# Later state-space output products and an earlier first tap on VectorE in a hybrid decoder layer

### What does this kernel compute?

```python
h = rmsnorm(x, g_pre_mix)
q, k, v, q_idx, k_idx, w_idx, u, g_att, g_ssm = split(h @ w_in)
y_att = attend(...)                      # the 256 best keys of each query, by an indexer's scores
...
_, xs = lax.associative_scan(combine, (a, bu), axis=1)
y = einsum('gcp,btgp->btgc', c, xs).real + d_skip * u
g = gelu(y); y_ssm = g * sigmoid(g @ w_glu + b_glu)
...
up = rmsnorm(x, g_pre_ffn) @ w_up                    # 1024 -> 2 x 4096
acc = conv_b + ext[:, 0:t] * conv_w[0] + ext[:, 1:t+1] * conv_w[1] + ext[:, 2:t+2] * conv_w[2]
a, b = split(acc)
f = (gelu(a) * b) @ w_down
```

### What does the change do?

In the first stage the output products of a batch stand at step 7 of the fifth third in place of step 3. In the last stage the order of VectorE's list for the first two feature pairs is another: the sum (4, 0) comes before the first weight splitting, the gated product of pair 0 after `low(1, 3)`, and the taps of pair 1 after `low(2, 3)`. The list of sums, from which semaphore counts are taken, follows. No operation is added or taken away.

```diff
-                if (j, k) == (4, 3):
+                if (j, k) == (4, 7):
                     y_products(b)
...
-    T_SUM = [(1, 0), (3, 0), (2, 0), (1, 1), (3, 1), (2, 1), (4, 0), (4, 1)]
+    T_SUM = [(1, 0), (3, 0), (2, 0), (1, 1), (3, 1), (4, 0), (2, 1), (4, 1)]
...
             turned_low(3, 1)
+            turned_sum(4, 0)
             low(1, 0, 1)
             turned_low(2, 0)
             turned_sum(2, 1)
...
             taps(0, 1)
             low(1, 3, 1)
+            finish(0)
             low(1, 4, 1)
-            turned_sum(4, 0)
             turned_sum(4, 1)
             low(1, 6, 1)
             turned_low(4, 0)
             combine(1, 3, 1, 0, 1, 3)
             turned_low(4, 1)
             combine(1, 4, 1, 1, 1, 2)
-            finish(0)
             low(2, 0, 0)
             add_parts(2, 0)
             low(2, 1, 0)
             combine(1, 5, 1, 0, 0, 1)
-            for o in range(2, 6):
-                low(2, o, 0)
+            low(2, 2, 0)
+            low(2, 3, 0)
             taps(1, 0)
+            low(2, 4, 0)
+            low(2, 5, 0)
             add_parts(3, 1)
```

### What does the profiler show before the change?

One profiled execution on the slowest core, in us unless ns is written; L12 is line 12 of the kernel. 1 busy time (PEld: TensorE's weight loads), 2 busy tenths in 40 slices (PEclk: granted clock), 3 DMA queues, 4 the chain that ended last, 5 costly groups with the idle time before them and its releaser, 6 DMA issues.

```text
span 2049.4 us, 36096 instructions
## 1 busy us (share of the span) xinstructions
PE 1958.9 (96%) x13731; PEld 1822.9 (89%) x13731; DVE 1485.8 (73%) x2587; ACT 793.6 (39%) x1286; POOL 307.7 (15%) x327
## 2 busy tenths in 40 slices
PE   5999999999988988999999999999999999999998
PEld 5969888899965676987989999999999999999998
DVE  5789988899747764427887777777777766666667
ACT  4343333332245652125654444444444441112123
POOL 0224333221334342130000000000000000000000
PEclk9999999999989999999999999999999999999999
DMA  6112222233231035422323232323232243432222
GB/s 160 56 40 77 87 65 81 74 99 104 80 101 36 1 125 184 144 103 94 114 63 93 62 92 62 92 62 92 62 92 62 72 144 105 143 108 90 89 94 83
DMA packets 186490, 183.72 MB, mean 90 GB/s; under 512 B 30618, under 2 KB 151866, under 8 KB 186242
## 3 DMA queue, kind: packets, MB, share of 16 engines
q1 hardware_dynamic: 185738, 180.12, 29.1%
q0 software_dynamic: 640, 2.10, 0.3%
HBM read 136.41 MB, written 44.86 MB: 88 GB/s over the span
## 4 chain that ended last, share of the span: by engine, by line
PE 45%; DVE 9%; ACT 3%; issue 2%; DVEq 0%; DMA 0%; SPq 0%; POOL 0%; ACTq 0%
PE ps L2990 22%; PE ps L59 21%; DVE f_acc L2763 2%; PE ps L3086 2%; DVE f_acc L2767 1%; ACT f_acc L2514 1%; ACT f_junk L2646 1%; DVE f_up L2778 1%; DVE f_z L2866 1%; PE ps L3024 1%; DVE f_z L2870 1%; DVE f_sums L2746 1%; DVE f_sums L2744 1%; DVE f_wst L2749 1%; ACT f_up L2558 0%
## 5 line engine op out<-in xcount | busy, mean ns | idle before, releaser
L1101 PE MATMUL ps<-g_hT_h,j_wh 128*128 128x344 f32 (+1 forms) x840 | 286.2, 341 | 6.5 <-ACT g_qiT L741 4.0
L2990 PE MATMUL ps<-g_xT_h,f_wh 128*128 128x258 f32 x992 | 283.1, 285 | 2.7 <-DVE f_wl L2758 0.3
L2990 PE MATMUL ps<-g_xT_l,f_wh 128*128 128x258 f32 x992 | 280.0, 282 | 0.0
L2990 PE MATMUL ps<-g_xT_h,f_wl 128*128 128x258 f32 x992 | 279.6, 282 | 0.0
L1101 PE MATMUL ps<-g_hT_h,j_wl 128*128 128x344 f32 (+1 forms) x840 | 269.5, 321 | 0.0
L1101 PE MATMUL ps<-g_hT_l,j_wh 128*128 128x344 f32 (+1 forms) x840 | 269.3, 321 | 0.0
L59 PE MATMUL ps<-f_gh,f_dwh 128*128 128x344 f32 x768 | 245.8, 320 | 1.6 <-DVE f_fT L2905 1.6
L59 PE MATMUL ps<-f_gl,f_dwh 128*128 128x344 f32 x768 | 245.4, 320 | 0.0
L59 PE MATMUL ps<-f_gh,f_dwl 128*128 128x344 f32 x768 | 245.1, 319 | 0.0
L2907 DVE TENSOR_TENSOR f_fT<-ps,f_fT 128x1032 f32<-128x1032 f32 x119 | 146.6, 1232 | 123.2 <-PE ps L59 123.2
L2990 PE MATMUL ps<-f_th,f_wh 128*128 128x258 f32 x744 | 211.4, 284 | 4.8 <-ACT f_up L2553 3.9
(11 more groups left out here) (473 smaller groups left out, 4256.7 us busy)
## 6 DMA issues: line engine op xcount, KB each, us to landing
f_wst<-in_w_up SPq DMA_DIRECT2D x64, 512.0 KB, 5.5
j_wst<-in_w_in SPq DMA_DIRECT2D x34, 512.0 KB, 4.6
d_prod<-f_acc SPq DMA_DIRECT2D x32, 516.0 KB, 3.4
f_gst<-d_prod SPq DMA_DIRECT2D x32, 516.0 KB, 5.7
f_dwst<-in_w_down SPq DMA_DIRECT2D x32, 512.0 KB, 4.1
d_gates<-j_ring SPq DMA_DIRECT2D x16, 516.0 KB, 3.0
m_gt<-d_gates SPq DMA_DIRECT2D x15, 516.0 KB, 4.8
a_k<-in_cache_k SPq DMA_DIRECT2D x16, 256.0 KB, 2.9
```

Of the source, the lines that this page charges most:

```text
L1101: mm = pe.matmul(ps[0:n, t % 2, 0:CH], w[:, s, k, 0:n], x[:, k, c * CH:(c + 1) * CH], start=(k == 0 and q == 0), stop=(k == KD - 1 and q = ...
L2990: mm = pe.matmul(ps[:, b + c, 0:HB], w[:, o, ks], x_[:, k, :], start=(o in (0, 1, 5) and k == 0 and n == 0), stop=(k == 3 and n == 2), ski ...
```

### What were the times without the change?

| | |
|---|---|
| median of 3 runs | 2051.26 us (2050.24 to 2052.92) |
| the profiled execution | 2051.07 us, span 2049.4 us |
| TensorE matmuls busy | 1958.9 us, 96% of the span |
| VectorE busy | 1485.8 us, 73% |
| ScalarE busy | 793.6 us, 39% |
| GpSimd busy | 307.7 us, 15% |
| mean granted TensorE clock | 0.983 |

### What was expected?

TensorE was taken to set the time, its few waits being for VectorE and ScalarE. About 9 us from the batches and some 2.4 us from the feature pairs made 11.4 us: 2039.9 us, range 2035 to 2046.

### What happened to the run time?

New time over old: 0.9936, so faster.

The changed kernel took 2035.74 us (median of 4 runs, 2035.22 to 2038.96) beside 2050.9 us before: a ratio of 0.9936, with a 95% interval of 0.9924 to 0.9948. That is 13.1 us less by the ratio (10.7 to 15.6) and 15.2 us by the medians. The profiled execution took 2035.6 us.

A forecast was written before the change was run, and what follows sets the result against it.

The forecast's parts named there:

- the main mechanism: State-space batches: TensorE waits 11.4 us for VectorE's states in seven of eight; four projection steps, 1.89 us, fill each wait.
- the sum of 11.4 us: Whole kernel: about 9 us from the state-space batches and some 2.4 us from the feature pairs, giving 2039.9 us.
- what one batch gains partly returns as the next one's wait: State-space batches: VectorE is late after two search passes, so not all 11.4 us of waits come back; about 9 us.
- The clock: State-space batches: the stretch with a 2.7 us wait got 0.95 clock; 0.05 of 35 us, 1.75 us, returns.
- The feature pairs: Last stage: next pair's sums start about 1.15 us sooner; the 3.9 us wait on GELU and evacuation loses some 2.4 us.
- what TensorE then does is bound by itself: Feature pairs: after the shortened GELU wait, TensorE's own work sets the time, so some 2.4 us goes.
- The way to slower: Seven batches: late GELU with 1.28 us table load holds next transposes, old waits stay; about 2060 us, slower 0.03.
- 0.8 was forecast: State-space batches: GELU needs 0.8 us after the products and should fit before the transpose 1.9 us later.

### Why was the prediction right, and which term was too small?

The time, 2035.74 us, came near the lower end of the 2035 to 2046 us that were forecast; the direction and the main mechanism, TensorE's waits for the states, held, and the sum of 11.4 us was too small beside 13.1 measured.

- **The main cause.** TensorE waited in seven of eight state-space batches for states that VectorE had not finished. Doing the output products four contraction steps later lets it do projection work meanwhile. With that move alone the kernel took 2038.34 us where, on the same chip, the kernel before took 2049.01, 10.2 us less by the ratio (6.8 to 13.5), and the waits fell from 11.4 to 1.8 us; with the whole change they fell to 2.6 us and the batches became 13.4 us shorter.
- **The step that failed: "what one batch gains partly returns as the next one's wait".** The prediction gave the batches 9 us, because VectorE starts every second batch late after two search passes; per pair of batches it counted 1.9 us and what VectorE's 1.9 to 3.5 us of idle time allows. How these make 9 it does not show. With nothing paid back its terms give 14.4 us: the seven waits (0.6, 2.7, 1.8, 2.7, 1.0, 2.4 and 0.2 us) lose at most the 1.89 us that four steps cover, 9.2 together, and the clock returns 1.75 us in each of the three stretches with long waits. Next to nothing was paid back: the waits lost 8.8 of those 9.2 us, and with the products moved by half the distance 5.2 of the 5.5 us that two steps can cover. VectorE had the room. Its waits for a batch's inputs before, 165 to 425 us (total us, times, longest):

```profile
DVE g_qT L906 <- ACT j_xin_s L770: 7.6, 3, 3.5
```

After, this row is gone. VectorE waits for inputs that TensorE and ScalarE deliver, so when TensorE runs ahead, VectorE starts earlier too: the eighth batch's first operation came 230.4 us after the first swap of inputs, 241.9 before. The first operation of those three batches, too, took 2.40 us each before, beside a subtraction on GpSimd, and 0.69 after. These collisions did not vanish but moved to small operations ahead of it, which took 0.89, 0.89 and 2.39 us in place of 0.17, so how much room that gave stays open.
- **The clock: right in kind, and in size for one stretch.** The prediction put 0.05 of 35 us, 1.75 us, on the stretch behind a long wait. Windows of the kernel before behind the three waits of 2.4 to 2.7 us (length, busy us of TensorE's matmuls and weight loads, VectorE, ScalarE and GpSimd, then granted clock, DMA share, GB/s):

```profile
240.00:252.00 12.00, 9.27 (x67) 8.83 (x66) 11.11 (x29) 4.17 (x6) 5.31 (x5) 0.86 0.09 24
...
312.00:324.00 12.00, 9.28 (x66) 8.82 (x65) 11.10 (x26) 3.96 (x6) 4.80 (x5) 0.86 0.08 26
...
382.00:396.00 14.00, 11.59 (x83) 10.82 (x83) 12.97 (x39) 4.86 (x8) 1.58 (x2) 0.88 0.19 58
```

0.14 x 12 + 0.14 x 12 + 0.12 x 14 is 5.0 us of TensorE's work, 1.7 a stretch. After, all stretches of the batches read 1.00. With five waits merely filled with useless matmuls the kernel took 2043.86 us where before took 2048.17, 4.5 us less (2.5 to 6.3), though nothing useful was moved. Waits shorter by 8.8 us and a clock worth 5.0 us make 13.8, beside 13.4 measured. Of the Trainium skill, "TensorE: Matmul & The Clock Gate" (What's actually happening) says that the clock is set by how busy the array has been recently; the traces agree in kind: it fell behind idle stretches and stayed up where they were filled.
- **The feature pairs: the size was right, the way in part luck.** The prediction expected the wait of 3.9 us to lose some 2.4 us; it lost 2.2, and the stretch of the pairs is 2.2 us shorter in the profiles. But that "what TensorE then does is bound by itself" did not hold: at full clock it finished the next product sooner and waited 2.2 us for the following evacuation, whose taps come only 1.1 us earlier, counted from the first split of x. The waits of the stretch are as long as before, 5.0 us beside 5.1. What was gained is clock: before, that product ran behind the 3.9 us wait at half speed (its matmuls followed each other every 0.22 us, and 0.12 us after it), and in the changed kernel the clock stayed at 1.00. With the new order alone the waits were the same, the clock fell to 0.91 there, and the stretch was only 0.8 us shorter; the kernel took 2046.46 us beside 2049.01, 2.7 us less (0.6 to 4.5).
- **The way to slower did not come.** It had GELU and its table load, now late, hold the next batch's transposes. ScalarE loads the table before the products end and the other table after GELU. Timeline of ScalarE after, seventh batch (start us, us, instruction, idle before):

```profile
375.12 1.28 ACT L783 ACT_TABLE_LOAD   x1
381.01 0.60 ACT L783 ACTIVATE g_qT<-ps 128x512 f32<-128x512 f32 x1 [4.61 <-PE ps L1282]
381.50 0.20 ACT L785 ACTIVATE g_qT<-ps 8x64 f32<-8x64 f32 x1
381.71 1.28 ACT L741 ACT_TABLE_LOAD   x1
383.01 0.46 ACT L741 ACTIVATE j_ring<-ps 128x344 f32<-128x344 f32 x1
```

GELU is done some 0.7 us after the products (0.8 was forecast), at 381.70, and the next batch's transposes start at 382.90. Between 165 and 440 us TensorE waits for nothing but the states.

### What carries over to other kernels?

Where the bounding engine waits in order for a slower chain, put independent work of its own ahead of the wait, as much as the wait is long, and check that what hangs on the delayed result still has room. A wait can cost more than its length: read the granted clock of the stretch behind it, and price that too. A wait that shrinks may come back one product later: add up the waits of the whole stretch. Before you subtract a "payback" by the engine that is waited for, look whether that engine's own start is set by the waiting one: its idle time then moves along, and so may the time that it loses to others.

### What did the runs show that was not expected?

The length of a wait did not alone decide whether the clock fell. In the kernel before, the fourth batch waited 1.78 us and its window read 1.00, and with half the distance waits of 1.78 and 1.77 us left it at 1.00; with useless matmuls in three other waits, 1.77 and 1.82 us went with 0.88. With only the last stage's order changed, the seventh batch waited 2.39 us and its window read 1.00, where the kernel before waited 2.41 us there and read 0.88. What made the difference stays open, and the 5.0 us of clock are those of one execution.

An operation of VectorE on 128x6 elements took 2.39 us where it starts with GpSimd's subtraction, and 0.17 us elsewhere. Timelines of GpSimd and VectorE in the changed kernel:

```profile
391.05 2.38 POOL L600 TENSOR_TENSOR j_wl<-j_wst,j_wh 128x1024 fp32r<-128x1024 f32 x1 [13.70 <-ACT j_wh L684]
391.06 2.39 DVE L943 TENSOR_TENSOR j_bits<-j_bits,j_put 128x6 int32<-128x6 int32 x1
```

```profile
404.35 0.17 DVE L943 TENSOR_TENSOR j_bits<-j_bits,j_put 128x6 int32<-128x6 int32 x1
```

So the collision that lengthened the first operation of the eighth batch before has moved to a small one ahead of it. "SBUF — State Buffer" of the Trainium skill (SBUF: two separate sides) says that VectorE and GpSimd share one pair of ports and that the loser blocks for the whole instruction; the rows agree, 2.39 beside 2.38 us.
